# Expert weights in DRAM, one 1 MB chunk at a time: four 2 KB pieces per partition, or one 8 KB piece

## What was changed

The host arranges each expert's gate, up and down weights so that a 1 MB chunk is one row of a new array, `[NEXP * 2, 128, 2048]`, with the 2,048 floats of a partition next to each other. The load then takes row `2 e + half` with 8 KB per partition, where before it took four pieces of 2 KB per partition from the original array. The contents of `e_raw`, the order of the issues and all waits are as before.

```diff
@@ load_expert
     for c in range((GU, DN)[part]):
         slot = part * GU + c
-        src = a[("w_e_gate", "w_e_up", "w_e_down")[slot // 2]][bass.ds(e, 1), :, :]
-        half = slice((c % 2) * 512, (c % 2) * 512 + 512)
-        src = src[:, half, :] if part == 0 else src[:, :, half]
         free(c)
-        sp.dma_start(raw[:, slot, :].rearrange("p (k n) -> p k n", k=4),
-                     src.rearrange("a (k p) n -> p (a k) n", p=P)).then_inc(raw_in[slot], 16)
+        sp.dma_start(raw[:, slot, :], a[("w_e_gate", "w_e_up", "w_e_down")[slot // 2]][bass.ds(e * 2 + c % 2, 1), :, :]
+                     .rearrange("a p n -> p (a n)")).then_inc(raw_in[slot], 16)
@@ layouts
-    out["w_e_gate"] = a["w_e_gate"][0]
-    out["w_e_up"] = a["w_e_up"][0]
-    out["w_e_down"] = a["w_e_down"][0]
+    for n in ("w_e_gate", "w_e_up"):
+        out[n] = np.ascontiguousarray(a[n][0].reshape(NEXP, 2, 4, P, DE).transpose(0, 1, 3, 2, 4)
+                                      .reshape(NEXP * 2, P, 4 * DE))
+    out["w_e_down"] = np.ascontiguousarray(a["w_e_down"][0].reshape(NEXP, KE, P, 2, 512).transpose(0, 3, 2, 1, 4)
+                                           .reshape(NEXP * 2, P, KE * 512))
```

## The computation

```python
# 32 experts in 4 groups; each token goes to the best 2 experts of its best group
grp = argmax(xf @ w_router_group)
top_v, top_i = top_k(le_sel, 2)
# token-expert pairs are sorted by expert and padded to blocks of MOE_BLOCK = 128 rows
def block_fn(xblk, e):                      # xblk: 128 x 1024
    h = silu(xblk @ w_e_gate[e]) * (xblk @ w_e_up[e])   # 1024 x 512 each
    return h @ w_e_down[e]                              # 512 x 1024
y = segment_sum(yb * buf_gate, buf_tok)
h = layer_norm(ALPHA * h + y)
```

## The kernel as it stood

| | |
|---|---|
| Time, median of 3 runs | 2254.17 us (2252.95 to 2255.11) |
| The profiled execution's own time | 2257.63 us |
| Its span in the trace | 2255.9 us |
| TensorE busy | 2075.2 us (92%) |
| VectorE busy | 1311.9 us (58%) |
| ScalarE busy | 955.3 us (42%) |
| GpSimd busy | 447.6 us (20%) |
| DMA | 176921 packets, 439.80 MB, mean 195 GB/s |
| of it `e_raw`, gate, up and down | 64 issues of 1024 KB each; median 12.0, 15.0 and 14.6 us from issue to landing |

### Profiler output for the unedited kernel

The page is one execution under the profiler, slowest core; times in us unless marked ns, Lnnn a source line. Parts: engine busy times, 40 slices in busy tenths (PEclk is TensorE's granted clock), DMA queues, the critical chain, the costliest instruction groups (busy, mean ns, idle before and its releaser), DMA issues. The chain is left out here.

```text
span 2255.9 us, 34590 instructions
## 1 busy us (share of the span) xinstructions
PE 2075.2 (92%) x10014; PEld 1665.9 (74%) x10015; DVE 1311.9 (58%) x1854; ACT 955.3 (42%) x1161; POOL 447.6 (20%) x539
## 2 busy tenths in 40 slices
PE   7999699999999999999999999569999999999980
PEld 6988477788877778887777888458777877777760
DVE  4440366533566653356665335568877768888845
ACT  3111133344323334432333442047666557777634
POOL 0001433200023320002320000113222223233224
PEclk9999799999999999999999999669999999999995
DMA  7331544522434442243342223189999989999966
GB/s 248 140 117 47 163 140 135 172 98 96 164 134 136 139 155 94 97 159 139 121 137 94 98 97 122 66 293 345 371 314 352 321 270 368 368 368 368 316 207 232
DMA packets 176921, 439.80 MB, mean 195 GB/s; under 512 B 20096, under 2 KB 21632, under 8 KB 175824
## 3 DMA queue, kind: packets, MB, share of 16 engines
q1 hardware_dynamic: 139264, 335.64, 41.3%
q0 software_dynamic: 33536, 89.12, 13.6%
q10 hardware_dynamic: 4064, 14.32, 1.6%
HBM read 391.54 MB, written 47.81 MB: 195 GB/s over the span
## 5 line engine op out<-in xcount | busy, mean ns | idle before, releaser
L1657 DVE TENSOR_TENSOR e_lo<-e_raw,e_hi 128x2048 fp32r<-128x2048 f32 x192 | 433.9, 2289 | 118.7 <-ACT e_hi L1606 111.4
L1606 ACT ACTIVATE e_hi<-e_raw 128x2048 fp32r<-128x2048 f32 x192 | 362.4, 1916 | 152.3 <-issue 65.5
L859 DVE TENSOR_TENSOR w_lo<-w_raw,w_hi 128x1024 fp32r<-128x1024 f32 (+1 forms) x167 | 195.6, 1171 | 363.7 <-ACT w_hi L705 363.4
L1081 PE MATMUL bank<-x_hi,w_hi 128*128 128x512 f32 x960 | 390.7, 407 | 11.5 <-DVE w_lo L859 11.3
L1083 PE MATMUL bank<-x_hi,w_lo 128*128 128x512 f32 x960 | 375.8, 391 | 0.0
L1082 PE MATMUL bank<-x_lo,w_hi 128*128 128x512 f32 x960 | 375.4, 391 | 0.0
L1724 PE MATMUL e_ps<-e_hi,e_x_hi 128*128 128x512 f32 x576 | 235.5, 409 | 12.2 <-DVE e_x_lo L1664 12.1
L1081 PEld LDWEIGHTS bank<-x_hi,w_hi 128*128 128x128 f32 x960 | 180.8, 188 | 79.7 <-issue 45.2
L1725 PE MATMUL e_ps<-e_lo,e_x_hi 128*128 128x512 f32 x576 | 231.7, 402 | 0.0
L1726 PE MATMUL e_ps<-e_hi,e_x_lo 128*128 128x512 f32 x576 | 231.7, 402 | 0.0
L1083 PEld LDWEIGHTS bank<-x_hi,w_lo 128*128 128x128 f32 x960 | 180.8, 188 | 39.2
(11 more groups left out here) (271 smaller groups left out, 3524.9 us busy)
## 6 DMA issues: line engine op xcount, KB each, us to landing
e_raw<-in_w_e_gate SPq DMA_DIRECT2D x64, 1024.0 KB, 12.0
e_raw<-in_w_e_up SPq DMA_DIRECT2D x64, 1024.0 KB, 15.0
e_raw<-in_w_e_down SPq DMA_DIRECT2D x64, 1024.0 KB, 14.6
w_raw<-in_w_cxb SPq DMA_DIRECT2D x72, 512.0 KB, 4.0
w_raw<-in_w_gates SPq DMA_DIRECT2D x72, 512.0 KB, 3.2
qkv_edge_w<-in_w_edge SPq DMA_DIRECT2D x8, 1024.0 KB, 6.6
val<-v_rows POOLq DMA_DIRECT2D x112, 64.0 KB, 2.6
bias<-in_score_bias POOLq DMA_DIRECT2D x16, 416.0 KB, 4.0
```

The source lines that it names most:

```text
L859: dve.tensor_tensor(w_lo[:, half % 2, 0:width], w_raw[:, half % 2, 0:width], w_hi[:, half % 2, 0:width].bitcast(F32), ALU.subtract).then_i ...
L1081: pe.matmul(ps, w_hi[:, half % 2, w], hi, start=start, stop=False)
L1606: act.activation(hi[:, slot, :], raw[:, slot, :], ACT.Copy).then_inc(hi_ok[part], 1)
L1657: dve.tensor_tensor(lo[:, slot, :], raw[:, slot, :], hi[:, slot, :].bitcast(F32), ALU.subtract)\
```

## On the chip

Faster: a run takes 1.4% less time than it did.

| | before | after |
|---|---|---|
| Time, median of 4 runs each | 2253.56 us (2251.65 to 2255.11) | 2223.18 us (2220.94 to 2224.55) |
| Ratio, 95% interval | | 0.9864 (0.9852 to 0.9876) |
| The profiled execution's own time and span | 2257.63 and 2255.9 us | 2223.48 and 2221.6 us |

What follows compares the result with a forecast made beforehand. DMA was taken to bound four stretches where new experts' weights load, TensorE the rest and the kernel's end. Of at most 20.6 us, three quarters, 15 us, came off 2254 us: 2239 us, between 2228 and 2254 us.

Steps and rivals of the forecast that it cites:

- The time of an 8 KB packet: Weight queue: 88 ns for 2 KB and 164 ns for 4 KB stores, carried on straight, give 315 ns.
- The time of an expert's loads: Weight queue: 6.29 MB of one expert fall to 17.8 us with 8 KB packets, just below TensorE's 18.4 us.
- the whole 19.9 us: Time for 6.29 MB of one expert before the change, from the weight queue's 75.84 MB in 240 us.
- TensorE's need: Blocks that reuse weights: 365 instructions in 80 us, 4.56 per us, so 18.4 us for a block's 84.
- the most this can return is what the four stretches lack: Four DMA-bound stretches lack 23, 26, 19 and 26 TensorE instructions, 94 at 4.56 per us: at most 20.6 us.
- three quarters: Share of the 20.6 us expected back over the four stretches: 15 us, since the margin is thin and gathers share engines.
- thin margin: 0.6 us per expert between loads at 17.8 us and TensorE's 18.4 us.
- The strongest way to the other side: Row gathers and scatters queue behind 315 ns packets; half a microsecond for each of 36 blocks, 2272 us; slower: 0.08.

## Review

### Why the prediction was wrong in size, and what the cause is

The main cause is shown. Before the change the 16 DMA engines had no room where new experts' weights come in: at least 16 packets were in flight in 99% of the time from 1900 to 2090 us, and weight packets of 2 KB took 87.9 ns each. In 8 KB packets the same bytes take 11% less (312.5 against 351.6 ns). The engines are as full as before (99% again), but that is enough for TensorE to run almost without a gap: its blocks follow at 18.1 us where they followed at 19.9 us. With the new array loaded in 2 KB pieces the kernel took 2253.07 us, as before the change; in 4 KB pieces 2232.04 us; with half the bytes in 2 KB pieces 2224.28 us. So the packet's time is the cause, not the place in DRAM and not the number of pieces.

TensorE's clock had a small part. In the profiled execution before, the granted clock fell from 2.4 to 1.2 GHz four times between 1526 and 2141 us, for 17.1 us in all, each time after TensorE had waited (3.2 us on VectorE's `e_hid` at the first, 0.9 to 1.1 us on it at the others); after the change it did not fall there. With the new array in 2 KB pieces it was low for only 6.8 us there, and yet the blocks from the third on took 649.3 us, against 651.1 us before and 618.9 us after. So the falls went with the waits, and without most of them the loss was still there.

Point by point:

- That DMA bound the stretches where the next expert's weights come in, and that TensorE would be the bound afterwards: right. Leaving out half of the bytes after the change brought nothing (2223.23 us, one execution), and TensorE is busy for 80.00 of 80 us.
- The time of an 8 KB packet, carried on in a straight line from packets of 2 and 4 KB, was put at 315 ns: it measured 312.5 ns, and 162.8 ns at 4 KB lies on the same line.
- The time of an expert's loads was put at 17.8 us, under what TensorE needs; it is 18.8 us (73.61 MB of loads in 220 us, 6.29 MB each), 0.7 us over. The step scaled the whole 19.9 us by the packet rate, but gathers and scatters keep their part of the engines (their 4 KB packets took 243 ns before and 245 ns after, from 1900 to 2090 us). An estimate from the shares of the queues that keeps that part gives 18.2 us; the shares also sum to 1.01 after the change where they summed to 1.05 before, and why is open. That slip cost nothing, because a run of new experts is short: the loads fall behind by about half a microsecond per block (ScalarE's steps are 18.6 us there, TensorE's 18.1 us), the slack ahead of TensorE takes it, and a block that reuses weights makes it good.
- TensorE's need was put at 18.4 us per block, 365 instructions in 80 us, from a stretch that was called nearly full (1720 to 1800 us). It is 18.1 us. The stretch held one block of 19.5 us, in which TensorE waited for VectorE (0.7 us on `e_x_lo`, before and after). That wait has nothing to do with the packets: the same block takes 19.4 us after the change and 19.5 us with half the bytes. It had only moved out of the stretch when 373 instructions were counted there after the change.
- **The failed step is the sum: "the most this can return is what the four stretches lack", 20.6 us, of which three quarters were taken.** The four stretches of 80 us (1560 to 1640 and 1880 to 2120 us) lie where new experts' weights come in, and their lack was counted against 365 instructions in 80 us. Against the rate of TensorE without waits they lacked 34, 31, 28 and 32 instructions (376, 370 and 374, and 278 in 60 us, which is 371 in 80, against the 342, 339, 346 and 339 of before), 125 in all, 26.7 us at 374 in 80 us. The runs of new experts also reach beyond the four stretches: from block to block, the 7 and 13 blocks around them that each load a new expert took 137.1 and 257.0 us before and 127.0 and 236.1 us after. That is 31.1 us returned, 4.4 us of it outside the stretches; one block from 1641 to 1663 us alone took 21.9 us before. And nothing had to be taken off: after the change these 20 blocks take 18.15 us each, so nearly all of the lack came back. The 15 us of the forecast thus fell short of the 31.1 us by 6.1 us for TensorE's rate, 4.4 us for the blocks not counted and 5.6 us for the quarter taken off for a thin margin. (The two profiled executions are 34.3 us apart, the one before being 4.1 us above its median; the medians differ by 30.4 us. Of the other 3.2 us, 1.2 us lie in the other blocks from the third on and the rest ahead of the third block. There the second block took 20.2 and 18.8 us; with the new array in 2 KB pieces it took 18.8 us too, so that part is not the packets.)
- The strongest way to the other side, long packets in whose wake row gathers hold TensorE up, did not happen. The gathers did land later (median 10.8 us from issue in place of 7.6 us), but after the change no wait of TensorE for gathered rows shows behind the first block.

The Trainium skill, "Perfetto Trace Analysis", section "DMA Optimizations", says that batching small transfers into larger ones, such as 2 KB into 4 or 8 KB, can dramatically improve throughput where the kernel is bound by DMA. The traces agree in direction and show 6%: 369, 386 and 392 GB/s with packets of 2, 4 and 8 KB from 1960 to 2040 us. The Trainium skill, "DMA: Bandwidth & Descriptors", section "Why small descriptors are slow (HBM only)", gives a fixed overhead of about 3 cycles per packet beside one cycle per 32 bytes; worked out from that, as an estimate, one packet of 8 KB would take 3.4% less time than four of 2 KB (259 cycles against 4 x 67). The packet records here show 11%, so what a packet costs beyond its bytes is larger in this kernel, and the measurement decides.

### What to carry to other kernels

Where the DMA share of a stretch stands at 1 and the compute engine falls short of its rate elsewhere, larger contiguous pieces per partition are worth at most what the packet records say, until another engine binds: here 11% of a packet's time became 8% of a block's. A straight line through two packet sizes already in the trace told the third (315 ns estimated, 312.5 ns measured). For the sum, take the compute engine's rate from its pace inside a group of matmuls or from a block that provably waits for nothing, not from the best 80 us of a trace, and count the lack from block to block over the whole stage: a stretch of fixed times holds other work after the change than before. Once the pace of loads comes near that of the compute engine, ask how long the runs are in which loads must keep up: slack carries a short run over.

### What the runs showed of the hardware

A weight packet's time is a straight line in its size while all engines are full: 87.9, 162.8 and 312.5 ns for 2, 4 and 8 KB, that is 13 ns and 37.4 ns for each KB more. With half the bytes, when 16 packets were in flight in only about half of the time, the mean was longer: 102.5 ns for 2 KB and 191.7 ns for 4 KB. Why was not tested. A DMA share above 1 does not by itself say that DMA binds: it was 1.02 after the change, where half of the bytes gave the same time.

Slack can hide a slower feeder, and a mark on the wrong engine then misleads. ScalarE's copy of the hidden rows in the same two blocks, with full loads after the change:

```profile
2101.29 0.57 ACT L1633 ACTIVATE e_h_hi<-e_ps 128x512 fp32r<-128x512 f32 x1
...
2115.79 0.58 ACT L1633 ACTIVATE e_h_hi<-e_ps 128x512 fp32r<-128x512 f32 x1
```

and with half the bytes:

```profile
2097.98 0.58 ACT L1633 ACTIVATE e_h_hi<-e_ps 128x512 fp32r<-128x512 f32 x1
...
2115.88 0.58 ACT L1633 ACTIVATE e_h_hi<-e_ps 128x512 fp32r<-128x512 f32 x1
```

At the end of the longest run of new experts ScalarE is 3.3 us late with full loads, one block later it is level, and TensorE starts the block behind at 2106.5 and 2106.6 us.
